# Turned softmax probabilities scaled by a diagonal matrix in the product that turns them

### Which function is being tuned?

```python
sc = jnp.einsum('bqhc,bqkc->bqhk', qa.astype(jnp.float32), c_sel.astype(jnp.float32))
sc = jnp.where(valid[:, :, None, :], sc, -jnp.inf)
p = jax.nn.softmax(sc, axis=-1).astype(c.dtype)
o_lat = jnp.einsum('bqhk,bqkc->bqhc', p, c_sel)
return jnp.einsum('bqhc,hcd->bqhd', o_lat, w_uv)
```

### What does the change do?

The multiplication of the rows on GpSimd is gone. GpSimd now multiplies the 128 by 128 identity by 1/sum, row by row, into one of four small buffers `share`, and the piece is turned by a plain product with that diagonal in place of a transposition against the identity. From the fifth item on GpSimd first waits until the item four before has been turned.

```diff
+    share = [place(f"share{i}", [P, P], GR + 86 * KB + 512 * i) for i in range(4)]
...
             for k in range(b + 1):
-                ins = t.transpose(bank(probs_bank(i) + k // 4, P, P * (k % 4)), p[:, P * k:P * (k + 1)], ident[:])
+                ins = t.matmul(bank(probs_bank(i) + k // 4, P, P * (k % 4)), p[:, P * k:P * (k + 1)], share[i % 4][:], start=True, stop=True)
...
             pool.wait_ge(sum_ready, i + 1)
-            p = probs_home(i)
-            g.tensor_scalar(p, p, row_sum[:, i:i + 1], 1.0, ALU.mult, ALU.mult).then_inc(probs_ready, 1)
+            if i >= 4:
+                pool.wait_ge(probs_turned, ITEMS + i - 3)
+            g.tensor_scalar(share[i % 4][:], ident[:], row_sum[:, i:i + 1], 1.0, ALU.mult, ALU.mult).then_inc(probs_ready, 1)
```

### What did one profiled run look like?

How to read it: one execution, slowest core, us unless ns; L and a number is a source line. 1 busy time by engine, 2 the same in 40 slices (tenths; PEclk the granted TensorE clock), 3 DMA queues, 4 the chain that set the end, 5 groups by cost and what they waited for, 6 DMA issues and landing times.

```text
span 2964.1 us, 37371 instructions
## 1 busy us (share of the span) xinstructions
PE 2824.7 (95%) x13573; PEld 2260.7 (76%) x13573; DVE 2132.0 (72%) x3870; ACT 1315.6 (44%) x2311; POOL 187.1 (6%) x202
## 2 busy tenths in 40 slices
PE   7998997899999999999999998998989899999997
PEld 4885676788888887788888886785667688888886
DVE  7888637889988567766666676897837866665568
ACT  4123745544444454433333453676754433333443
POOL 2150000000000000000000000122620000000000
PEclk9988999999999999999999999999999999999999
DMA  6542033244445884344448753111023344545854
GB/s 231 166 134 38 9 135 121 82 163 154 153 159 187 278 263 140 110 158 155 153 160 285 248 191 104 45 43 34 2 97 124 98 162 163 164 160 188 300 195 145
DMA packets 345414, 436.83 MB, mean 147 GB/s; under 512 B 29686, under 2 KB 191518, under 8 KB 345055
## 3 DMA queue, kind: packets, MB, share of 16 engines
q1 hardware_dynamic: 342274, 428.46, 44.2%
q10 hardware_dynamic: 2956, 5.99, 0.6%
HBM read 317.59 MB, written 116.50 MB: 146 GB/s over the span
## 4 chain that ended last, share of the span: by engine, by line
PE 80%; DVE 12%; DMA 3%; ACT 3%; issue 2%; POOL 1%; SPq 0%; DVEq 0%; ACTq 0%
PE psum L1992 37%; PE psum L1443 21%; PE psum L2872 6%; PE psum L1083 5%; PE psum L1983 3%; DMA ada_piece<-in_w_ada 1%; PE psum L3075 1%; DVE ada_acc L3931 1%; PE psum L3088 1%; PE psum L4119 1%; PE psum L3062 1%; ACT probs L499 1%; DMA ada_w<-in_w_ada 1%; DVE x_t L1689 1%; PE psum L442 1%
## 5 line engine op out<-in xcount | busy, mean ns | idle before, releaser
L1443 PE MATMUL psum<-far_op,far_op 128*128 128x512 f32 x2772 | 629.4, 389 | 0.0
L1443 PEld LDWEIGHTS psum<-far_op,far_op 128*128 128x128 f32 x2772 | 520.1, 188 | 108.0
L1992 PE MATMUL psum<-x_b,w_near 128*128 128x512 f32 x1440 | 346.1, 389 | 0.8 <-DVE w_near L1615 0.8
L1992 PE MATMUL psum<-x_t,w_near 128*128 128x512 f32 x1440 | 337.1, 389 | 2.3 <-ACT psum L1729 2.3
L1992 PE MATMUL psum<-x_t,w_far 128*128 128x512 f32 x1440 | 336.3, 389 | 0.0
L1992 PEld LDWEIGHTS psum<-x_t,w_near 128*128 128x128 f32 x1440 | 270.0, 188 | 59.6 <-ACT psum L1729 3.6
L1992 PEld LDWEIGHTS psum<-x_b,w_near 128*128 128x128 f32 x1440 | 270.4, 188 | 57.5 <-issue 1.2
L1992 PEld LDWEIGHTS psum<-x_t,w_far 128*128 128x128 f32 x1440 | 270.2, 188 | 56.5 <-ACT u_keep L1741 0.4
L1214 DVE TENSOR_TENSOR far_op<-far_a,far_op 128x512 fp32r<-128x512 f32 x231 | 160.7, 696 | 176.9 <-ACT far_op L1207 175.5
L1207 ACT CAST far_op<-far_a 128x512 fp32r<-128x512 f32 x231 | 143.9, 623 | 315.9 <-PE psum L1443 307.7
L1992 PE MATMUL psum<-x_b,w_far 128*128 128x512 f32 x720 | 177.9, 397 | 8.7 <-DVE val_row L1861 8.7
(11 more groups left out here) (522 smaller groups left out, 4831.1 us busy)
## 6 DMA issues: line engine op xcount, KB each, us to landing
far_a<-row_ops SPq DMA_DIRECT2D x231, 256.0 KB, 2.8
row_ops<-hidden SPq DMA_DIRECT2D x99, 512.0 KB, 5.5
raw<-in_ffn_w SPq DMA_DIRECT2D x88, 512.0 KB, 4.4
col_sums<-hidden SPq DMA_DIRECT2D x66, 512.0 KB, 5.6
far_b<-col_sums SPq DMA_DIRECT2D x132, 256.0 KB, 3.2
raw<-in_w_up SPq DMA_DIRECT2D x44, 512.0 KB, 3.8
hidden<-in_ffn_w SPq DMA_DIRECT2D x44, 512.0 KB, 5.3
far_b<-in_ffn_w SPq DMA_DIRECT2D x66, 256.0 KB, 3.1
```

The costliest lines, as they stand in the source:

```text
L1443: ins = t.matmul(bank(b + n), l[slot][:, rows], r[slot][:], start=(fresh and i == 0 and m == 0), stop=(i == FH - 1 and m == 2), skip_group ...
L1992: ins = t.matmul(bank(b), at[:, l, cols], x[:, k, r], start=(start and k == 0 and m == 0), stop=(k == 3 and m == 2), skip_group_check=not ...
```

### How long did it take before?

| | us |
|---|---|
| time, median of 3 runs | 2965.87 (2963.13 to 2967.82) |
| time of the profiled execution | 2965.89 |
| its span in the trace | 2964.1 |
| PE busy / DVE busy / ACT busy / POOL busy | 2824.7 / 2132.0 / 1315.6 / 187.1 |

### What was predicted before the run?

TensorE was taken to bound the attention's second half, where some 15 of 20 us added would stay; with 0 to +2 us from the first half the sum was +16 us, 2982 us, range 2973 to 2989.

### Faster or slower?

The kernel now needs 0.87% more time.

The changed kernel takes 2991.24 us (median of 4, 2990.32 to 2992.30) against 2966.18 us for the kernel before in the same comparison: ratio 1.0087, 95% interval 1.0073 to 1.0101. It is 25 us slower. The profiled execution has a span of 2988.5 us against 2964.1 us.

A forecast was written before the change was run, and what follows sets the result against it.

The forecast's parts named there:

- two records a piece: Turn on TensorE: a plain float32 product is recorded twice, a transposition once, for each of 288 pieces.
- the second half of the attention: Blocks 4 to 7: 208 pieces add 20 us to TensorE, of which some 15 stay.
- the first half: Blocks 0 to 3: 8 us more TensorE work against 6 us of GpSimd off the chain, net 0 to +2.
- The price of a piece: Turn on TensorE: a piece goes from 128 to about 226 ns, so 288 pieces cost 28 us more.
- How much idle time TensorE could fill: Blocks 4 to 7: TensorE has only about 5 us of idle time to fill with added work.
- The gain of the narrow GpSimd steps: GpSimd's scaling ahead of a turn, up to 3.04 us in the chain, becomes one 128 wide.
- the case named for the other side: Turn on TensorE: diagonal product takes one 128 ns record; about 12 us gain, 2954 us; chance of faster by over 0.2% 0.04.
- The delay passed on to the next weights' load: After the attention: the next weights' load waits for the last turn, so the delay passes to the end.

### Why was the prediction wrong?

The prediction was slower by 16 us, 2982 us with a range to 2989 us; measured were 2991.24 us, 25 us more than before. The direction and the cause that it named were right: two records a piece in place of one, on an engine with little room. The sizes were not. In the traces the second half of the attention (blocks 4 to 7) grew by 21.5 us where 15 were forecast, the first half (blocks 0 to 3) by 2.0 us where 0 to 2 were, and the stage began 0.6 us later: 24.1 of the 24.4 us between the spans.

**The main cause of the outcome** is the turn itself. A transposition of a 128 by 128 float32 piece is one record on TensorE at a pace of 107 ns, a plain float32 product of the same size is two records and 223 ns, and the second half of the attention has TensorE as its bound (76.7 of 82.9 us busy before). Shown: with the product alone put into the kernel before, with everything else as it was, the kernel took 2989.29 us, and with the transposition alone put back into the changed kernel it took 2961.21 us; the kernel before took 2964.21 us beside both.

**Two records a piece: right.** The count of records of the turn went from 288 to 576.

**The price of a piece: too low, and this is the step that failed most.** The transposition that is saved was priced too high. The prediction set 128 ns for a transposition and 2 * 113 = 226 ns for a product, 98 ns more. The first figure was a length of eight pieces divided by eight, and held the fixed part of an item; the second was a distance of starts within one long run, and held none. Fitted alike, from the chains of both kernels, an item costs about 0.17 us + 0.107 us a piece when transposed ((1.02 - 0.70) / 3) and 0.19 us + 0.223 us a piece by product ((1.98 - 1.31) / 3). Eight pieces by product took 1.98 us, 248 ns each, so a piece costs 121 ns more in place of 98: 25.1 us for the last four blocks where the prediction had 20. The product's 226 ns were close to the measured 223; it is the 128 ns, of which 21 are not pace, that made the difference of the two too small. This is about 5 of the 8 us by which the sum fell short.

By a page of the Trainium skill, "FP8 and Floating Point Precision", section TensorE Precision Notes, true float32 takes four passes through the array. The trace agrees: twelve reduced-precision products of 512 columns, whose operands the kernel holds as fp32r, took 2.76 us in the chain, 57 ns per 128 columns, and the 223 ns of a float32 piece are 3.9 times that. The section Terms of "TensorE: Matmul & The Clock Gate" of the Trainium skill calls the transpose mode four times faster for float32. Against the plain float32 product the measurement is 0.223 / 0.107 = 2.1 times, and it decides.

**How much idle time TensorE could fill: slightly too much.** The prediction let 5 us of the added work vanish into gaps of the second half. TensorE's idle time there fell only from 6.2 to 2.9 us, and the half grew by 21.5 of the 25.1 us added. With the change in blocks 4 to 7 alone the kernel took 2986.06 us, 22 us more than the kernel before beside it.

**The first half: too low, and near in the traces by luck.** The prediction set 8 us of added work against 6 us of GpSimd's steps taken off the chain, and expected 0 to 2 us of net loss. The stretch from the first turn to the first of block 4 did grow by just 2.0 us, but the kernel before lost up to 1.7 us there to a low clock (0.67 from 2084 to 2088 us, where the changed kernel had 1.00). Between two runs whose clocks are alike there (0.93 and 0.92 in the mean), with the change in blocks 0 to 3 alone and in blocks 4 to 7 alone, the stretch took 66.9 and 63.5 us, so the change costs 3.0 to 3.4 us there. The added work is 80 * 0.121 = 9.7 us. With the product alone, wide steps kept, the stretch took 67.7 us, 4.2 us more, so TensorE's idle time hid some 5.5 us of the 9.7; the narrow steps gave back 0.8 us (67.7 to 66.9) with the product and 2.1 us (63.5 to 61.4) with the transposition, not 6. With the change in blocks 0 to 3 alone the kernel took 2968.30 against 2964.21 us, 4.1 us more, with an interval of 0 to 5.6.

**The gain of the narrow GpSimd steps: too high in the case named for the other side.** That case gave 12 us if the diagonal product ran at the transposition's pace. With the narrow steps and the old turn the kernel took 2961.21 against 2964.21 us, a gain of 3 us. The second half took 82.8 us against 82.9. Of TensorE's waits there in the kernel before, ScalarE and VectorE ended 4.4 us and GpSimd only 2.3 us. The narrow steps left 0.2 us of the latter, and in that run a pause let TensorE's clock fall to 0.50, which cost 1.6 us. And a 128 wide step isn't always short, as the last section shows.

The delay passed on to the next weights' load and from there to the end, as forecast: its issue moved from 2192.7 to 2216.9 us, by 24.2 us, and the end of the span by 24.4 us.

### What carries over to other kernels?

A transposition and a plain product with a diagonal look alike in the code, but in float32 the product costs twice the time, here 223 against 107 ns for each 128 by 128 piece; scaling for free in the turn pays only where TensorE has room. Before work is moved to the engine that bounds a stage, count what the other engine's relief is worth there: here 18.6 us less of GpSimd's work in the second half went with only 0.3 us less time (104.5 us for that half, against 104.8 us with the product in place and the wide steps kept). Price both sides of a swap in the same way, both as a run of the length that the kernel has. And look at the granted clock of a stretch before its time is compared across two traces.

### What did the runs show of the hardware that was not expected?

The 128 wide step on GpSimd had a median of 0.37 us, but took up to 2.4 us at times (ns min/median/max):

```profile
L3565 POOL TENSOR_SCALAR share<-ident,row_sum x64: 365/371/2387, 2046.4 to 2202.4; 128x128 f32<-128x128 f32 x64
```

The timeline of the changed kernel (start us, us, engine, line, operation, [idle time before]) shows two pairs of long ones (x2), each beside a VectorE operation with two tensors to read:

```profile
2093.58 1.48 DVE L3471 TENSOR_TENSOR_SCAN ranks_low<-one_col,equal 128x640 f32<-128x640 f32 x1
2093.64 1.94 POOL L3565 TENSOR_SCALAR share<-ident,row_sum 128x128 f32<-128x128 f32 x2 [5.79 <-DVE row_sum L3497]
...
2096.31 0.87 DVE L3473 SCALAR_TENSOR_TENSOR equal<-ranks_low,wanted,equal 128x640 f32<-128x640 f32 x1
2096.43 1.33 POOL L3565 TENSOR_SCALAR share<-ident,row_sum 128x128 f32<-128x128 f32 x2 [0.85 <-DVE row_sum L3497]
```

A pair of the same steps took 0.72 us beside an operation with one tensor to read:

```profile
2087.02 0.86 DVE L3467 TENSOR_SCALAR_CACHE_REDUCE count_junk<-select,limit 128x640 bf16<-128x640 f32 x1
2087.14 0.72 POOL L3565 TENSOR_SCALAR share<-ident,row_sum 128x128 f32<-128x128 f32 x2 [0.49 <-DVE row_sum L3497]
```

"GPSIMD Engine Reference" of the Trainium skill, section Specifications, says that GpSimd's way to SBUF is shared with VectorE and contended when VectorE reads two inputs there. The trace agrees: the pair took 1.94 us beside the scan of two tensors and 0.72 us beside an operation that reads one. No run varied the VectorE operation alone, so this rests on the overlap in the traces. It limits what narrowing a GpSimd step can bring.

The other surprise is the fixed part of a group of products. It comes to 0.17 us for a transposed item and 0.19 us for one turned by product (the fits above), and to 0.14 us for the values of an item, which took 1.02 us for 16 records and 1.90 us for 32 in the changed kernel's chain. Ahead of many such groups TensorE's weight loads stand still for 0.17 us, with nothing that the profile shows to wait for:

```profile
2091.00 1.42 PEld L3076 LDWEIGHTS psum<-share,p 128*128 128x128 f32 x12 [0.17 <-issue]
```

What causes it is not shown. It makes a pace from one long run too low for short groups.
